# A 512-column operand for the projection of heads 1 to 7, and another order of the routing and of expert 0's slots

**Profiler page.** One profiled execution on the slowest core, in us unless ns is written; L12 is line 12 of the kernel. 1 busy time (PEld: TensorE's weight loads), 2 busy tenths in 40 slices (PEclk: granted clock), 3 DMA queues, 4 the chain that ended last, 5 costly groups with the idle time before them and its releaser, 6 DMA issues.

```text
span 2126.6 us, 42236 instructions
## 1 busy us (share of the span) xinstructions
PE 1796.1 (84%) x17850; PEld 1354.2 (64%) x17851; DVE 864.0 (41%) x1392; ACT 691.1 (32%) x954; POOL 191.2 (9%) x167
## 2 busy tenths in 40 slices
PE   7999999999999999998977776666666666666699
PEld 7899999999878888887753443333333333333477
DVE  4555445554464445444433332222222222222274
ACT  4466655566654434333320111100011010110173
POOL 3433233223100000000000000000000000000000
PEclk9999999999999999999989998888888999988899
DMA  9555545454445555556759999999999999999972
GB/s 180 152 134 138 133 126 135 119 137 128 131 157 191 186 197 191 188 195 240 279 208 426 425 425 427 427 425 425 427 428 427 426 425 427 427 426 426 425 279 87
DMA packets 258914, 593.01 MB, mean 279 GB/s; under 512 B 31530, under 2 KB 171050, under 8 KB 225322
## 3 DMA queue, kind: packets, MB, share of 16 engines
q1 hardware_dynamic: 258858, 592.19, 74.7%
HBM read 590.07 MB, written 2.10 MB: 278 GB/s over the span
## 4 chain that ended last, share of the span: by engine, by line
PE 58%; DMA 34%; ACT 3%; DVE 2%; issue 1%; DVEq 1%; ACTq 1%; SPq 0%
DMA ring<-in_w_e_down 33%; PE bank L713 22%; PE bank L509 16%; PE bank L899 5%; PE bank L957 4%; PE bank L872 2%; ACT ring L1011 1%; PE bank L616 1%; ACT L1011 1%; PE bank L858 1%; PE bank L918 1%; PE bank L849 1%; DVEq L1325 1%; DMA ring<-in_w_out 0%; ACT wh L1011 0%
## 5 line engine op out<-in xcount | busy, mean ns | idle before, releaser
L1011 ACT ACTIVATE wh<-ring 128x2048 fp32r<-128x2048 f32 x156 | 298.3, 1913 | 218.9 <-DMA ring<-in_w_in 99.3
L872 PE MATMUL bank<-ring,mo 128*32 128x128 f32 x6144 | 216.4, 301 | 134.0 <-DMA ring<-in_w_e_up 114.1
L1011 ACT ACTIVATE mo<-bank 128x128 f32<-128x128 f32 (+5 forms) x232 | 72.5, 323 | 711.9 <-PE bank L886 308.9
L872 PEld LDWEIGHTS bank<-ring,mo 128*32 128x32 f32 x6144 | 187.8, 121 | 177.7 <-DMA ring<-in_w_e_up 143.7
L1547 DVE TENSOR_TENSOR wl<-ring,wh 128x2048 fp32r<-128x2048 f32 x86 | 197.0, 2292 | 218.2 <-ACT wh L1011 218.2
L899 PE MATMUL bank<-ring,mo 128*32 128x512 f32 x1024 | 163.5, 768 | 93.1 <-DMA ring<-in_w_e_down 87.3
L463 POOL TENSOR_TENSOR wl<-ring,wh 128x512 fp32r<-128x512 f32 x132 | 171.7, 1333 | 342.9 <-ACT wh L1011 342.9
L509 PE MATMUL bank<-xh,wh 128*128 128x256 f32 x1088 | 162.4, 296 | 3.0 <-ACT xh L1011 3.0
L1715 DVE TENSOR_TENSOR x_tok<-x_tok,bank 128x512 f32<-128x512 f32 x256 | 158.3, 680 | 0.0
L509 PE MATMUL bank<-xl,wh 128*128 128x256 f32 x1088 | 154.1, 289 | 0.0
L899 PEld LDWEIGHTS bank<-ring,mo 128*32 128x32 f32 x1024 | 33.8, 125 | 187.0 <-DMA ring<-in_w_e_down 97.1
(11 more groups left out here) (354 smaller groups left out, 2350.4 us busy)
## 6 DMA issues: line engine op xcount, KB each, us to landing
ring<-in_w_e_down SPq DMA_DIRECT2D x64, 2048.0 KB, 26.2
ring<-in_w_e_up SPq DMA_DIRECT2D x64, 2048.0 KB, 26.2
ring<-in_w_in SPq DMA_DIRECT2D x116, 1024.0 KB, 5.5
ring<-in_w_e_gate SPq DMA_DIRECT2D x32, 2048.0 KB, 30.3
xnT<-in_w_e_gate SPq DMA_DIRECT2D x16, 2048.0 KB, 29.6
mo<-in_w_e_gate SPq DMA_DIRECT2D x16, 2048.0 KB, 33.9
ring<-in_w_out SPq DMA_DIRECT2D x16, 1024.0 KB, 5.2
ring<-in_w_ple_gate SPq DMA_DIRECT2D x8, 2048.0 KB, 15.1
```

The source lines that it names most:

```text
L872: m = mm(bank[b][32 * j:32 * j + 32, 0:P], xw[:, 8 * (i % 2) + k, :], m_gu[piece][:, k, j * P:j * P + P], start=(i % 2 == 0 and k == 0), s ...
L1011: return act.activation(out, in_, func, **kw)
```

**Old kernel.**

| | before |
|---|---|
| median of 3 runs (lowest to highest) | 2133.97 us (2130.94 to 2138.09) |
| the profiled execution, its own time | 2128.3 us |
| its span | 2126.6 us |
| TensorE matmul busy | 1796.1 us (84%) |
| VectorE busy | 864.0 us (41%) |
| ScalarE busy | 691.1 us (32%) |
| chain that ended last | PE 58%, DMA 34%, ACT 3%, DVE 2% |

**Task.**

```python
def layer(x):
    xn   = rms_norm(x, mix_norm)
    proj = xn @ w_in                      # (256, 14864): all mixers' inputs and the three gates
    out_a = sliding_window_sink_attention(...)   # 8 query heads, 2 key/value heads
    out_b = stick_breaking_attention(...)        # 8 heads
    out_c = gated_delta_net(...)                 # 8 heads, 4-tap convolution ahead, chunks of 64
    merged = sum_b sigmoid(gate_b) * (out_b @ w_branch_b)
    x = x + merged @ w_out
    h = rms_norm(x, ffn_norm)
    x = x + hierarchical_moe(h)           # best of 4 groups, then best 2 of its 8 experts
    return x + sigmoid(rms_norm(x, ple_norm) @ w_ple_gate) * (p @ w_ple_proj)
```

**Modification.** In heads 1 to 7 the high and the low part of x, which now lie in one tensor, are the two halves of one 512-column operand for the high weights; the low weights still multiply the high part alone, into the first half of the bank. The halves of the bank are added by a VectorE reduction, which replaces ScalarE's copy. Head 0 and the stages behind the heads keep their matmuls. In the routing the counts are computed first, the positions have a semaphore of their own, two memsets go to GpSimd, and expert 0 needs no slot numbers from `jobs`; its gate and up pieces change slots, and the first four experts are written out for TensorE instead of looped.

```diff
+        assert xnT_at == x_tok_at + 4 * KT * S
+        xhl = nc.alloc_sbuf_tensor_at("xhl", [P, 2, KT, S], F32R, offset=x_tok_at)
+        xh, xl = xhl[:, 0], xhl[:, 1]
...
+                if isinstance(e, int) and e == 0 and i < 2:
+                    return sp.dma_start(m_flat[i], weu_v[:, ds(e, 1), i * 4096:i * 4096 + 4096])
+                if isinstance(e, int) and e == 0 and i < 4:
+                    return sp.dma_start(m_flat[i], weg_v[:, ds(e, 1), (i - 2) * 4096:(i - 2) * 4096 + 4096])
...
+            pool.wait_ge(*event("jobs", 1))
+            pool.memset(swT, 0.0)
+            pool.memset(ysb, 0.0)
+            pool.drain().then_inc(sem("y"), 1)
...
+            PIECES = ((0, 6), (6, 12), (12, 20), (20, 32))
+
+            def wide(h, q, hold):
+
+
+                s = q // 4
+                p, to = s % PAIRS, bank[s % 2]
+                if q % 4 == 0:
+                    pe.wait_ge(*event("raw", 8 * h + s - 1))
+                    pe.wait_ge(*event("w_hi", 8 * h + s + PRO + 1))
+                for i in range(*PIECES[q % 4]):
+                    if i == KT:
+                        pe.wait_ge(*(event("v_lo", 4 * h + s // 2 + 4) if s % 2 == 0 else event("w_lo", 4 * h + s // 2 + 2)))
+                    if hold and i == PIECES[q % 4][1] - 1:
+                        hold()
+                    if i < KT:
+                        m = mm(to[:].rearrange("p (a n) -> p a n", a=2), wh[p][:, i, :], xhl[:, :, i, :], start=(i == 0), stop=False,
+                               skip_group_check=True)
+                    else:
+                        m = mm(to[:, 0:S], wl[p][:, i - KT, :], xh[:, i - KT, :], start=False, stop=(i == 2 * KT - 1),
+                               skip_group_check=True)
+                if q % 4 == 3:
+                    m.then_inc(sem("tile_mm"), 1)
...
-                mix(h - 1, h, lambda q, hold=None: dense(h, q, hold))
+                mix(h - 1, h, lambda q, hold=None: wide(h, q, hold))
...
+            mm(bank[6][0:NE, 128:256], O[:, 0, :], ones[:], start=True, stop=False)
+            mm(bank[6][0:NE, 128:256], O[:, 1, :], ones[:], start=False, stop=True).then_inc(sem("counts"), 1)
             mm(bank[7][:, 0:32], upper[:], O[:, 0, :], start=True, stop=False, skip_group_check=True)
             mm(bank[7][:, 32:64], upper[:], O[:, 1, :], start=False, stop=False, skip_group_check=True)
             mm(bank[7][:, 32:64], ones[:], O[:, 0, :], start=False, stop=False, skip_group_check=True)
-            mm(bank[6][0:NE, 128:256], O[:, 0, :], ones[:], start=True, stop=False)
-            mm(bank[6][0:NE, 128:256], O[:, 1, :], ones[:], start=False, stop=True).then_inc(sem("counts"), 1)
             pe.wait_ge(*event("windows", 1))
             for t in range(TT):
-                mm(bank[7][:, t * 32:t * 32 + 32], cntb, upper[0:NE, 0:NE], start=False, stop=(t == 1),
-                   skip_group_check=True)
+                m = mm(bank[7][:, t * 32:t * 32 + 32], cntb, upper[0:NE, 0:NE], start=False, stop=(t == 1),
+                       skip_group_check=True)
+            m.then_inc(sem("places"), 1)
...
-            def window(v, gate_full, full, odd):
-
+            def window(v, gate_full, full, odd, first=False):
+
+
+                at = (2, 3, 0, 1) if first else (0, 1, 2, 3)
...
-                    piece, n = (i + 6 * odd, gate_full) if i < 2 else (i, full)
+                    piece, n = (at[i] + 6 * odd, gate_full) if i < 2 else (at[i], full)
...
+                first = isinstance(h, int) and e == 0
+                w0 = 0 if first else pe.value_load(jobs[0:1, 1, ds(e, 1)], min_val=0, max_val=64)
                 more = pe.value_load(jobs[0:1, 0, ds(e, 1)], min_val=0, max_val=7)
-                w0 = pe.value_load(jobs[0:1, 1, ds(e, 1)], min_val=0, max_val=64)
                 with pe.Fori(0, more + 1) as w:
-                    window(w0 + w + 1, gate_full, full, odd)
+                    window(w0 + w + 1, gate_full, full, odd, first)
...
+                act.wait_ge(*event("raw", 8 * n - 2))
...
+                act.wait_ge(*event("raw", 8 * n))
...
+            def add_halves(s, h):
+
+                to = (raw_dn[:, 0, 3:], raw_dn[:, 1, 3:], raw_dn[:, 2, 3:], raw_v, raw_sb[:, 0, :], raw_sb[:, 1, :],
+                      raw_z, raw_sw)[s]
+                dve.wait_ge(*event("tile_mm", 8 * h + s + PRO + 1))
+                dve.tensor_reduce(to, bank[s % 2][:].rearrange("p (a n) -> p n a", a=2), AX.X, ALU.add).then_inc(sem("raw"), 1)
+
+            def mix(n, next_tap, next_silu, lo, evac):
...
+                evac(0)
                 lo(2)
...
                 lo(3)
+                evac(1)
...
+                evac(2)
                 lo(4)
...
+                    if r == 3:
+                        evac(3)
...
+                evac(4)
                 lo(6)
...
+                evac(5)
                 lo(7)
...
+                evac(6)
                 lo(8)
+                evac(7)
...
-            dve.wait_ge(*event("slots", 1))
+            dve.wait_ge(*event("places", 1))
             pos = bank[7][:, 0:64].rearrange("p (t e) -> p t e", t=TT)
             stt(rt[:, 9], pos, 1.0, O, ALU.add, ALU.mult)
+            nxt()
+            ts(posw[:, 0:2, :], rt[:, 9], 1.0, None, ALU.subtract).then_inc(sem("hidden"), 1)
+            dve.wait_ge(*event("slots", 1))
             dve.tensor_copy(jobs[0:1, 2, :], bank[2][0:1, 0:32])
             dve.tensor_copy(jobs[0:1, 1, :], bank[2][0:1, 32:64])
             ts(jobs[0:1, 0, :], bank[2][0:1, 64:96], 1.0, None, ALU.subtract).then_inc(sem("jobs"), 1)
-            nxt()
-            ts(posw[:, 0:2, :], rt[:, 9], 1.0, None, ALU.subtract)
-            dve.memset(swT, 0.0)
-            dve.memset(ysb, 0.0)
-            dve.drain().then_inc(sem("y"), 1)
-            dve.engine_nop().then_inc(sem("hidden"), 1)
             dve.engine_nop().then_inc(sem("x2"), 1)
+            nxt()
...
+                if not isinstance(e, int):
+                    w0 = dve.value_load(jobs[0:1, 1, ds(e, 1)], min_val=0, max_val=64)
+                    c0 = dve.value_load(jobs[0:1, 2, ds(e, 1)], min_val=0, max_val=NSLOT)
+                else:
+                    w0 = c0 = 0
                 more = dve.value_load(jobs[0:1, 0, ds(e, 1)], min_val=0, max_val=7)
-                w0 = dve.value_load(jobs[0:1, 1, ds(e, 1)], min_val=0, max_val=64)
-                c0 = dve.value_load(jobs[0:1, 2, ds(e, 1)], min_val=0, max_val=NSLOT)
```

More of the change, by code:

```diff
@@ L96, in hybrid_trunk @@
             ("pool_step", ("iota", "ident", "consts")),
-            ("pe_step", ("ksw_ss", "rows_bc", "abT", "vT", "ab_tok", "gc", "lT_mm", "logits", "pT_mm", "counts", "slots")),
+            ("pe_step", ("ksw_ss", "rows_bc", "abT", "vT", "ab_tok", "gc", "lT_mm", "logits", "pT_mm", "counts", "places", "slots")),
             ("act_step", ("x_rms0", "x_rms", "ksw_sq", "ksw_rt", "v_raw", "abT_sb", "vt_sw", "ab_sp", "gc_exp", "x1_rms", "gexps")),
@@ L217, in hybrid_trunk @@
         unit_slot = [ring[:, 2048 * i:2048 * i + 2048].rearrange("p (t n) -> p t n", t=4) for i in range(PAIRS)]
-        xh = nc.alloc_sbuf_tensor_at("xh", [P, KT, S], F32R, offset=x_tok_at)
-        xl = nc.alloc_sbuf_tensor_at("xl", [P, KT, S], F32R, offset=xnT_at)
+        assert xnT_at == x_tok_at + 4 * KT * S
+        xhl = nc.alloc_sbuf_tensor_at("xhl", [P, 2, KT, S], F32R, offset=x_tok_at)
+        xh, xl = xhl[:, 0], xhl[:, 1]
         wh = [nc.alloc_sbuf_tensor_at(f"wh{p}", [P, KT, P], F32R, offset=ring_at + 8192 * (PAIRS + p)) for p in range(PAIRS)]
@@ L875, in window @@
                             if i == 2 and k == 0 and j == 0:
-                                m.then_inc(sem("mused1"), 1)
+                                m.then_inc(sem(f"mused{at[1]}"), 1)
                     if i == 1:
@@ L882, in window @@
                     else:
-                        m.then_inc(sem(f"mused{i}"), 1)
+                        m.then_inc(sem(f"mused{at[i]}"), 1)
                 pe.wait_ge(*event("sw", v))
@@ L887, in window @@
                     if t == 0:
-                        m.then_inc(sem("mused3"), 1)
+                        m.then_inc(sem(f"mused{at[3]}"), 1)
                 m.then_inc(sem("swT_mm"), 1)
@@ L924, in _ @@
             pe.wait_ge(*event("wpp_in", 16))
[L925 to L928, removed]
+            for e in range(4):
+                expert(e // 2, e % 2)
+                ple_part(e)
             with pe.Fori(2, NE // 2) as h:
@@ L1080, in decay_rows, with evacuate @@
                 act.drain().then_inc(sem("Gb"), 1)
-            def evacuate(s, h):
+            def evacuate(s):
                 to = (raw_dn[:, 0, 3:], raw_dn[:, 1, 3:], raw_dn[:, 2, 3:], raw_v, raw_sb[:, 0, :], raw_sb[:, 1, :],
                       raw_z, raw_sw)[s]
-                act.wait_ge(*event("tile_mm", 8 * h + s + PRO + 1))
+                act.wait_ge(*event("tile_mm", s + PRO + 1))
                 f(to, bank[s % 2][:, 0:S], ACT.Copy).then_inc(sem("raw"), 1)
@@ L1183, in _ @@
```

(19 more changed lines are left out.)

**Forecast.** TensorE was taken to bound heads 1 to 7, and the DMA the stretch from expert 1's first piece to the end. From 2134 us, 42 (55 won less 13 returned) and 7 came off: 2085 us, range 2066 to 2106.

**Effect.** The edit saved 0.9% of the run time.

The changed kernel takes 2113.62 us (median of 4 runs, 2111.86 to 2114.93); the kernel before, run beside it, takes 2133.05 us (2130.94 to 2138.09). The ratio is 0.991, with a 95% interval from 0.9898 to 0.9922: about 19 us, 0.9%, were won, where 49 us were forecast.

What follows compares the result with a forecast made beforehand.

Steps and rivals of the forecast that it cites:

- the joining: Heads 1 to 7: a 512-column matmul for each 256-column pair saves 61 ns, 16 times per tile, 56 tiles: 55 us.
- 143 ns each: Heads, xl products: 116.4 us for 816 matmuls of 256 columns, so a pair costs about 286 ns against 225 for 512.
- TensorE sets the pace in the heads: Heads 1 to 7: TensorE busy 148.08 us of 150, so time taken from its queue comes off the end.
- 13 us come back through VectorE: Heads: adding the halves and evacuating on VectorE, 0.69 us per read, gives back 13 us, about 2 us a head.
- 7 us in the routing: Routing: swapped slots free about 4.5 us earlier, a shorter chain starts some 3 us sooner; together 7 us off the end.

**Why the prediction was wrong: the price of a 256-column matmul.**

**The main cause.** A matmul's price goes here by its columns. In a row of matmuls a 256-column one already started every 120 ns and a 512-column one every 231 ns, so joining two saves 9 ns, not 61. With the joined matmul split again into two of 256 columns, the rest of the code as changed, a head took 63.28 us instead of 62.38: the joining gave 0.9 us a head, some 6 us in all, where the forecast had 55.

**The step that failed: "143 ns each".** The forecast priced a 256-column matmul by dividing the busy sum of a group, the products of the high weights and the low part of x (116.4 us), by its count (816). A matmul's record runs from its start to its modelled end, 288 ns, and reaches far into the next one, and the group's sum also holds what passes at the edges of a piece, where a matmul's start is followed by the next one only after 200 ns or more. The starts of 16 such matmuls in a row, 238.92 to 240.84 us, gave 120 ns. The price for 512 columns was taken another way, a full stretch of the projection stage divided by its count (150 us by 668, 225 ns), and is about right (227 ns from start to start there, 231 ns here). The two prices that were subtracted were not of the same kind, and their difference was mostly the error of one of them. The Trainium skill, "TensorE: Matmul & The Clock Gate", section "Back-to-back issue gap", gives an isolated matmul at full clock N/2.4 + 2.5 ns; an estimate by it is 109 and 216 ns, so a joined pair would save 2.5 ns. The trace agrees that columns set the price, with 120 and 231 ns, and has 9 ns for the pair. The same section gives 131 ns for matmuls of 512 columns in a sustained row; here, in float32r, 227 and 231 ns were measured, and the measurement decides.

**TensorE sets the pace in the heads: right.** It was busy 148.08 us of 150 before and 149.71 after, at a granted clock of 1.00, and a head's period, from one head's first mixer matmul to the next one's, went from 64.30 to 62.38 us.

**"13 us come back through VectorE": wrong in sign.** The forecast took 13 us off for adding the two halves on VectorE. The reductions cost VectorE 0.68 to 0.69 us each, as forecast, but no wait for them shows on TensorE apart from 0.4 us at the end of the heads. When the additions were left out and ScalarE copied the first half of each bank where it had copied the tiles before, a head took 63.55 us, 1.17 us more. On ScalarE the copy of a head's last tile had to wait for TensorE, and behind it came a table load of 1.28 us and a logarithm whose chain TensorE waited for (5.1 us in six heads before, no such wait after). With the copy gone the load falls into ScalarE's idle time; it is not saved, as both kernels load tables 77 times. So of the 1.92 us that a head became shorter, about half is the joining and half is the copy that left ScalarE, a gain for which the forecast had no term. The first pass agrees: no wait for ScalarE stands in it in the kernel before, and there a head went from 63.29 to 62.37 us, the joining's 0.9 us alone. The Trainium skill, "ScalarE: Activation LUTs", section "What ACT_TABLE_LOAD costs", puts the load at about 1283 ns, and the trace's 1.28 us agrees.

**"7 us in the routing": of the right order in the trace, and not settled in the time.** The forecast was 3 us from a shorter chain and 4.5 us from loading expert 1's weights into slots that come free earlier. Expert 1's weights were asked for 20.1 us earlier, of which 12 us are the heads, 3 us the shorter chain and 5 us the swapped slots, the last two about as forecast. With the routing part alone the kernel took 2127.9 us against 2132.27, 4.4 us less. With the operand alone it took 2122.41 us, 9.9 us less. The two make 14 us and the whole change 19 us; part of the other 5 us may be scatter, and no run shows where they arise. With the slots alone put back the ratio to the kernel before went from 0.991 to 0.9934, about 5 us, with overlapping intervals. Whether writing out the first four experts costs time is open too: TensorE stops between their matmuls with nothing to wait for, 7.9 us in all from 1080 to 1260 us in the changed kernel, 10.6 us with the slots put back and 2.3 us with the slots put back and a loop; but with the operand alone, where the experts are looped, it is 5.5 us, and the loop did not change the time (2116.75 against 2117.06 us).

**The sum.** Forecast: 55 - 13 + 7 = 49 us. Shown: 12 us in the heads, by the lead at the eighth pass in one trace of each kernel (the parts measured one by one are 0.9 and 1.17 us a head), and the rest of the 19 us behind them.

**What to carry to other kernels.**

Take a matmul's price from the starts of several in a row at the same clock, and take both prices of a comparison that way; busy time divided by count is no pace where records overlap. Joining matmuls that share weights saved only a small part of each pair here, 9 ns of 240, although 896 of the 17851 weight loads went with them. Before moving a small copy to another engine, look at what stands behind it in the first engine's queue: here a copy of 0.39 us held a table load of 1.28 us in a chain that the bottleneck waited for.

**What the hardware showed that was not expected.**

A moving operand in two runs that lie 16 KB apart in each partition (the high and the low half) starts every 231 ns, one in a single run of 512 columns every 227 ns in the projection stage: 4 ns. That the gap between the runs is the reason was not tested. The first float32r matmul behind a float32 one of the mixers takes longer: in the median 204 ns instead of 120 to the next start for 256 columns (high weights, high part of x, in the kernel before), 316 instead of 231 for 512. TensorE can stop for 3 us in a row of equal matmuls with no semaphore to wait for, in the first passes of the expert code (3.15 us once with that code in a loop, 2.9 us with it written out); the idle time is put to issue. Whether the stops are instruction loading was not tested by itself.
